# Weight units split in two instructions per engine, and root-mean-square norms with paired statistics, in a two-block transformer kernel

## What was changed

Each unit of weights is split by two instructions of half its tiles on ScalarE and two on VectorE, and TensorE waits for the half that its tile lies in. A stage's first products wait for four tiles of the transposed block at a time instead of eight. The root-mean-square norm behind a product (post norm) scales the statistics inside the square, adds the two halves in one instruction, multiplies the products by the gain in PSUM before the root is there, and then makes the scaling and the residual sum in one instruction. The norm in front of a stage (pre norm) takes its squares by halves, and, in g1, d and x, its gain is a row applied with the scaling, where it was a column applied tile by tile (eight instructions of 128 columns an engine) after the transposes; f3 keeps the columns.

```diff
+        def unit_halves(n):
+            _, tiles, cols = units[n]
+            return slice(0, tiles // 2 * cols), slice(tiles // 2 * cols, tiles * cols)
...
+            def take(u, t):
+                part = u, 2 * t // units[u][1]
+                if part not in split_seen:
+                    split_seen.add(part)
+                    e.wait_ge(*w_lo_full.at(part))
...
                 for t in range(tiles):
+                    take(u, t)
...
-            def x_ready(st, *blocks):
-                for b in blocks:
-                    e.wait_ge(*x_lo_full.at(((before[st], b), 1)))
+            def x_ready(st, b, q):
+                e.wait_ge(*x_lo_full.at(((before[st], b), q)))
...
-                    e.activation(w_hi[u % SPLIT_SLOTS][:, 0:tiles * cols], raw[u % RAW_SLOTS][:, 0:tiles * cols], ACT.Copy).then_inc(*w_hi_full.next(u))
+                    for k, sl in enumerate(unit_halves(u)):
+                        e.activation(w_hi[u % SPLIT_SLOTS][:, sl], raw[u % RAW_SLOTS][:, sl], ACT.Copy).then_inc(*w_hi_full.next((u, k)))
...
-                    turned_hi(xT, b, (st, b), KD, 0, (4, 5), pre_gain[pre_norms[st]] if st in pre_norms else None)
+                    turned_hi(xT, b, (st, b), KD, 0, (4, 5), pre_gain[pre_norms[st]] if st == "f3" else None)
...
-                    e.wait_ge(*dve_step.at((st, "out", b, 1)))
-                    e.activation(work[:, b, :], resid[:, b, :], ACT.Square, accum_out=stats[:, b, 0:1]).then_inc(*act_step.next((st, "pre squares", b)))
+                    for c in range(2):
+                        sl = slice(512 * c, 512 * c + 512)
+                        e.wait_ge(*dve_step.at((st, "out", b, c)))
+                        sq = e.activation(work[:, b, sl], resid[:, b, sl], ACT.Square, scale=D ** -0.5, accum_out=stats[:, b, c:c + 1])
...
-                    e.wait_ge(*w_hi_full.at(u))
-                    e.tensor_tensor(l, raw[u % RAW_SLOTS][:, 0:size], h.bitcast(F32), ALU.subtract).then_inc(*w_lo_full.next(u))
+                    for k, sl in enumerate(unit_halves(u)):
+                        h, l = w_hi[u % SPLIT_SLOTS][:, sl], w_lo[u % SPLIT_SLOTS][:, sl]
+                        e.wait_ge(*w_hi_full.at((u, k)))
+                        e.tensor_tensor(l, raw[u % RAW_SLOTS][:, sl], h.bitcast(F32), ALU.subtract).then_inc(*w_lo_full.next((u, k)))
...
+            def gained(st, b, c):
+                ps = half(closing[st][2] + 2 * b + c)
+                if b == 0 and c == 0:
+                    e.wait_ge(*gain_g_full.at(st))
+                e.tensor_tensor(ps, ps, gain_g[:, 512 * c:512 * c + 512], ALU.mult).then_inc(*dve_step.next((st, "gained", b, c)))
...
-                e.tensor_scalar(work[:, b, :], resid[:, b, :], s, None, ALU.mult).then_inc(*dve_step.next((st, "pre", b)))
+                for c in range(2):
...
+                        d = e.scalar_tensor_tensor(work[:, b, sl], resid[:, b, sl], s, gain_b[:, sl], op0=ALU.mult, op1=ALU.mult)
...
-                    e.tensor_tensor(s[:, 2:3], s[:, 0:1], s[:, 1:2], ALU.add).then_inc(*dve_step.next())
-                    own()
-                    power_ready(s[:, 2:3], k / D, RMS_EPS * k, (st, "mean", b))
+                    mean_of_halves(s, s[:, 2:3], RMS_EPS * post_norms[st][1] ** -2, (st, "mean", b))
+                    gained(st, b, 1)
                     e.wait_ge(*pool_step.at((st, "rsqrt", b)))
...
-                        e.scalar_tensor_tensor(wk[:, sl], half(closing[st][2] + 2 * b + c), s[:, 2:3], gain_g[:, sl],
-                                               op0=ALU.mult, op1=ALU.mult).then_inc(*dve_step.next((st, "freed", b, c)))
-                        own()
-                        e.tensor_tensor(row[:, sl], row[:, sl], wk[:, sl], ALU.add).then_inc(*dve_step.next((st, "out", b, c)))
+                        e.scalar_tensor_tensor(row[:, sl], half(closing[st][2] + 2 * b + c), s[:, 2:3], row[:, sl],
+                                               op0=ALU.mult, op1=ALU.add).then_inc(*dve_step.next((st, "freed", b, c), (st, "out", b, c)))
```

More of the change, by code:

```diff
@@ L136, in build_program @@
         stats = sbuf("stats", [P, NB, 32])
-        pre_names = ("ffn1_pre_g_2", "mix_pre_g_2", "mem_g_2", "xattn_pre_g_2", "ffn2_pre_g_2")
+        pre_names = ("ffn1_pre_g_2", "mem_g_2")
         pre_gain = {name: sbuf(f"cols_{name}", [P, KD]) for name in pre_names}
@@ L381, in clear @@
                     emptied[k] = []
[L383 to L387, removed]
+            def take(u, t):
[3 more added lines that the diff above has]
+                    e.wait_ge(*w_lo_full.at(part))
             def half_F(u, m, x, k0, bk):
-                w, (_, tiles, cols) = take(u), units[u]
+                w, (_, tiles, cols) = parts(u), units[u]
                 if m == 0:
@@ L399, in half_F, with rows @@
                     mm.then_inc(*psum_full.next(("unit", u)))
-            def rows(u, x, b, k0, psums, opens, closes, events, halves=(0, 1)):
-                w, (_, tiles, cols) = take(u), units[u]
+            def rows(u, x, b, k0, psums, opens, closes, events, halves=(0, 1), later=None):
+                w, (_, tiles, cols) = parts(u), units[u]
                 for c in halves:
@@ L408, in rows @@
                     for t in range(tiles):
+                        if later and t == 4:
+                            later()
+                        take(u, t)
                         for i, (ai, wi) in enumerate(PASSES):
@@ L435, in hand_on @@
                 elif st in pre_norms:
-                    turn(work[:, b, :], (st, b), (4, 5), KD, [[(dve_step, (st, "pre", b))]])
+                    turn(work[:, b, :], (st, b), (4, 5), KD, [[(dve_step, (st, "pre", b, c))] for c in range(2)])
                 else:
                     turn(resid[:, b, :], (st, b), (4, 5), KD, [[(dve_step, (st, "out", b, c))] for c in range(2)])
-            def x_ready(st, *blocks):
-                for b in blocks:
-                    e.wait_ge(*x_lo_full.at(((before[st], b), 1)))
+            def x_ready(st, b, q):
+                e.wait_ge(*x_lo_full.at(((before[st], b), q)))
             def ext_products(*keys):
@@ L459, in opening @@
                 u0 = first[st] if st != "x" else first[st] + 4
-                ready(0)
                 clear(0, 1)
                 for s in range(4):
+                    if s % 2 == 0:
+                        ready(0, s // 2)
                     if s == 3:
@@ L465, in opening @@
                     rows(u0 + s, x, 0, 2 * s, acc[0], s == 0, s == 3, [(st, "open", 0)] if s == 3 else [])
-                ready(1)
                 clear(2, 3)
                 for s in range(4):
+                    if s % 2 == 0:
+                        ready(1, s // 2)
                     rows(u0 + s, x, 1, 2 * s, acc[1], s == 0, s == 3, [("unit", u0 + s)] + [(st, "open", 1)] * (s == 3))
@@ L508, in ffn @@
                 for b in range(NB):
-                    x_ready(st, b)
+                    x_ready(st, b, 0)
                     clear(2 * b, 2 * b + 1)
@@ L515, in ffn @@
                             names.append((st, "gu"[k - 2], b))
-                        rows(u0 + k, xT, b, 0, [ps], True, True, names)
+                        rows(u0 + k, xT, b, 0, [ps], True, True, names, later=(lambda: x_ready(st, b, 1)) if k == 0 else None)
                         if b == 0 and k == 2:
@@ L563, in mixer_ac @@
                 clear(0, 1, 2, 3)
-                opening(st, xT, lambda b: x_ready(st, b), lambda: hand_on(before[st], 1), lambda c: act_step if c else dve_step)
+                opening(st, xT, lambda b, q: x_ready(st, b, q), lambda: hand_on(before[st], 1), lambda c: act_step if c else dve_step)
                 if st == "a0":
@@ L625, in mixer_b @@
                 st, m, u0 = "b", at["b"], first["b"]
-                opening(st, xT, lambda b: x_ready(st, b), lambda: hand_on(before[st], 1), lambda c: act_step)
+                opening(st, xT, lambda b, q: x_ready(st, b, q), lambda: hand_on(before[st], 1), lambda c: act_step)
                 for i in range(2):
@@ L808, in mixer_x @@
                 hand_on("d", 1)
-                opening(st, m.mT, lambda b: None, lambda: None, lambda c: dve_step)
-                x_ready(st, 0, 1)
+                opening(st, m.mT, lambda b, q: None, lambda: None, lambda c: dve_step)
+                for b in range(NB):
+                    x_ready(st, b, 1)
                 for what, n in order_x:
@@ L875, in hi_to @@
                     u = split[0]
-                    _, tiles, cols = units[u]
                     if u >= SPLIT_SLOTS:
@@ L907, in gather @@
                         e.wait_ge(*dve_step.at((before[st], "pre" if before[st] in pre_norms else "out", b)))
-                    e.activation(work[:, b, 512 * c:512 * c + 512], half(base + 2 * b + c), ACT.Square,
+                    e.activation(work[:, b, 512 * c:512 * c + 512], half(base + 2 * b + c), ACT.Square, scale=D ** -0.5 / post_norms[st][1],
```

(69 more changed lines are left out.)

## What the kernel has to compute

```python
def rms_norm_2(x, g):
    xf = x.astype(jnp.float32)
    y = xf * lax.rsqrt(jnp.mean(xf * xf, axis=-1, keepdims=True) + EPS)
    return (y * g.astype(jnp.float32)).astype(x.dtype)

# first block, layer i
h = layer_norm(DN_ALPHA * h + y, ln1_g[i], ln1_b[i])
h = layer_norm(DN_ALPHA * h + swiglu(h, ffn_w_gate_up[i], ffn_w_down[i]), ln2_g[i], ln2_b[i])

# second block
f = swiglu_2(rms_norm_2(h, ffn1_pre_g[l]), ffn1_w1[l], ffn1_w3[l], ffn1_w2[l])
h = h + 0.5 * rms_norm_2(f, ffn1_post_g[l])
u = rms_norm_2(h, mix_pre_g[l])
...
h = h + rms_norm_2(merged @ w_out[l], mix_post_g[l])
c = memory_cross_attention(rms_norm_2(h, xattn_pre_g[l]), rms_norm_2(mem, mem_g[l]), ...)
h = h + rms_norm_2(c, xattn_post_g[l])
f = swiglu_2(rms_norm_2(h, ffn2_pre_g[l]), ...)
h = h + 0.5 * rms_norm_2(f, ffn2_post_g[l])
```

## The kernel as it stood

| what | value |
|---|---|
| busy: TensorE products / VectorE / ScalarE | 1919.0 us (95%) / 1123.9 us (55%) / 882.1 us (44%) |
| mean DMA rate | 170 GB/s |
| mean granted TensorE clock, of full speed | 0.988 |
| boundary f3 to g1, 1290 to 1326 us: TensorE busy | 30.32 of 36 us, clock 0.92 |
| boundary g1 to d, 1494 to 1524 us: TensorE busy | 23.10 of 30 us, clock 0.96 |
| boundary d to x, 1688 to 1728 us: TensorE busy | 38.40 of 40 us, clock 0.96 |
| boundary x to g2, 1808 to 1838 us: TensorE busy | 23.31 of 30 us, clock 0.96 |
| end, 2006 to 2027 us: TensorE busy | 12.73 us |
| 280 to 320 us, inside an FFN: TensorE busy | 40.00 of 40 us |

### Its profile

One profiled execution on the slowest core, in us unless ns is written; L12 is line 12 of the kernel. 1 busy time (PEld: TensorE's weight loads), 2 busy tenths in 40 slices (PEclk: granted clock), 3 DMA queues, 4 the chain that ended last, 5 costly groups with the idle time before them and its releaser, 6 DMA issues.

```text
span 2026.5 us, 30090 instructions
## 1 busy us (share of the span) xinstructions
PE 1919.0 (95%) x13026; PEld 1742.0 (86%) x13026; DVE 1123.9 (55%) x1428; ACT 882.1 (44%) x1121; POOL 41.1 (2%) x62
## 2 busy tenths in 40 slices
PE   7999999979999988999999999999988998999998
PEld 5879997758998886998787999799977987889996
DVE  3665545546554666554555654555446757645453
ACT  3644443533443453443354444344435535544442
POOL 0000000000000000000000000000000000000000
PEclk9999999989999999999999999999999999999999
DMA  8636555434655642655663655466546325626552
GB/s 247 212 99 213 181 187 170 167 104 155 196 177 195 208 146 91 208 181 187 187 228 105 197 179 186 151 192 187 187 159 190 122 93 186 214 79 194 179 184 79
DMA packets 245961, 344.58 MB, mean 170 GB/s; under 512 B 9581, under 2 KB 211949, under 8 KB 245830
## 3 DMA queue, kind: packets, MB, share of 16 engines
q1 hardware_dynamic: 244816, 341.95, 52.2%
q10 hardware_dynamic: 918, 0.63, 0.1%
q0 software_dynamic: 96, 0.08, 0.0%
HBM read 341.51 MB, written 1.13 MB: 169 GB/s over the span
## 4 chain that ended last, share of the span: by engine, by line
PE 60%; DVE 8%; ACT 6%; issue 2%; DMA 2%; SPq 1%; POOL 1%; POOLq 0%; ACTq 0%
PE bank L396 32%; PE bank L410 24%; DVE w_lo L1268 4%; ACT w_hi L880 3%; DMA w_raw<-a_w_qkv 1%; PE bank L424 1%; PE bank L555 1%; ACT c_p L975 1%; DVE work L1356 0%; SPq L1875 0%; PE bank L545 0%; DVE resid L1359 0%; DMA w_raw<-c_w_qkv 0%; DVE resid L1344 0%; DVE stats L1316 0%
## 5 line engine op out<-in xcount | busy, mean ns | idle before, releaser
L1268 DVE TENSOR_TENSOR w_lo<-w_raw,w_hi 128x2048 fp32r<-128x2048 f32 (+1 forms) x309 | 698.7, 2262 | 649.8 <-ACT w_hi L880 649.1
L880 ACT ACTIVATE w_hi<-w_raw 128x2048 fp32r<-128x2048 f32 (+1 forms) x309 | 583.0, 1892 | 532.2 <-PE bank L396 239.9
L396 PE MATMUL bank<-xT_hi,w_hi 128*128 128x256 f32 x2496 | 713.1, 286 | 2.8 <-ACT b_silu_r L1079 2.8
L396 PE MATMUL bank<-xT_lo,w_hi 128*128 128x256 f32 x2496 | 707.3, 283 | 0.0
L396 PE MATMUL bank<-xT_hi,w_lo 128*128 128x256 f32 x2496 | 707.3, 283 | 0.0
L396 PEld LDWEIGHTS bank<-xT_hi,w_hi 128*128 128x128 f32 x2496 | 479.9, 192 | 13.0 <-issue 7.9
L396 PEld LDWEIGHTS bank<-xT_lo,w_hi 128*128 128x128 f32 x2496 | 480.0, 192 | 0.2
L396 PEld LDWEIGHTS bank<-xT_hi,w_lo 128*128 128x128 f32 x2496 | 479.9, 192 | 0.0
L410 PE MATMUL bank<-w_hi,xT_hi 128*128 128x256 f32 (+2 forms) x656 | 222.1, 339 | 30.4 <-DVE w_lo L1268 18.3
L410 PE MATMUL bank<-w_lo,xT_hi 128*128 128x256 f32 (+2 forms) x656 | 216.7, 330 | 0.0
L410 PE MATMUL bank<-w_hi,xT_lo 128*128 128x256 f32 (+2 forms) x656 | 216.5, 330 | 0.0
(11 more groups left out here) (274 smaller groups left out, 1786.4 us busy)
## 6 DMA issues: line engine op xcount, KB each, us to landing
w_raw<-ffn_w_gate_up SPq DMA_DIRECT2D x88, 1024.0 KB, 5.1
w_raw<-ffn_w SPq DMA_DIRECT2D x66, 1024.0 KB, 5.3
w_raw<-ffn_w_down SPq DMA_DIRECT2D x44, 1024.0 KB, 5.0
w_raw<-a_w_qkv SPq DMA_DIRECT2D x24, 1024.0 KB, 5.7
w_raw<-w_in SPq DMA_DIRECT2D x18, 1024.0 KB, 5.2
w_raw<-b_w_in SPq DMA_DIRECT2D x12, 1024.0 KB, 5.2
w_raw<-c_w_qkv SPq DMA_DIRECT2D x12, 1024.0 KB, 5.1
w_raw<-a_w_o SPq DMA_DIRECT2D x8, 1024.0 KB, 5.0
```

The costliest lines, as they stand in the source:

```text
L396: mm = e.matmul(ps[:, m, :], w[wi][:, t, m * P:(m + 1) * P], x[ai][:, k0 + t, :], start=t == 0 and i == 0, stop=t == tiles - 1 and i == 2)
L880: e.activation(w_hi[u % SPLIT_SLOTS][:, 0:tiles * cols], raw[u % RAW_SLOTS][:, 0:tiles * cols], ACT.Copy).then_inc(*w_hi_full.next(u))
L1268: e.tensor_tensor(l, raw[u % RAW_SLOTS][:, 0:size], h.bitcast(F32), ALU.subtract).then_inc(*w_lo_full.next(u))
```

## On the chip

Change in run time: -1.6%.

The changed kernel takes 2001.25 us in the median (1997.7 to 2002.9), beside 2033.51 us for the kernel before: a ratio of 0.984, with a 95% interval of 0.9824 to 0.9856. The profiled execution took 1997.7 us, the fastest of the four; that of the kernel before, with 2028.25 us, was also faster than all its timed runs.

A forecast was written before the change was run, and what follows sets the result against it. The prediction took TensorE to bound the kernel; about 13 us from norms, 6 from weight waits and 1 from four-tile waits, less 2 in the attention stages, made about 18 us: 2014 us, range 2004 to 2024.

The forecast's parts named there:

- What bounds the kernel: Whole kernel: TensorE, busy 95% of the span, is the bound; only its idle time at boundaries, attention stages and end is winnable.
- The norms: At four stage boundaries and the end: shorter norm chains win 4 to 5 us twice, 2, 0.5 and 1.5, about 13 us.
- two residual sums: On each block's chain behind a post norm: two sums of 0.69 us go, about 1.4 us saved.
- a square by halves: On each block's norm chain: squares by halves take about 0.5 us off the 1.06.
- eight gain copies: On each block's norm chain: eight copies, 2.17 us, become two plain ones of about 1.1; VectorE's follow them.
- waits by four tiles: At TensorE's waits for a stage's transposed block: waiting for four tiles at a time wins 1 us more.
- The units: At TensorE's 18.3 us of waits for low parts of weights: halves make tiles ready sooner, winning a third, 6 us.
- the attention stages: There the added ScalarE and VectorE instructions, mostly hidden in idle time elsewhere, cost an allowed 2 us.
- The price of the instructions: In every weight unit: halving costs ScalarE about 0.2 us more and VectorE about 0.1, mostly hidden in earlier idle time.
- The strongest rival: The 309 units' added instructions delay softmax and norms beyond the gain, about 2040 us; slower by over 0.3%: chance 0.05.

## Afterwards

### Why the prediction was right in its direction and wrong in its size

**The main cause.** The kernel became 32 us faster because TensorE's idle time fell by 33 us, from 107.5 to 74.6 us, and the larger part of that is the split of the weight units in halves. Added alone to the kernel before, it took the time from 2032.8 to 2008.2 us, and the idle time to 86.7 us. The new norms alone, with the tiles kept where they lay, took the time from 2033.6 to 2023.0 us. The two sum to 35 us, and the changed kernel with the tiles in their old place took 1995.9 us, 37 less than before. The forecast's 18 us stand against these 37; that it came nearer is luck, since the tiles that the change moved, which it did not see, cost time (below).

**What bounds the kernel: right.** The forecast said that TensorE bounds it and that only its idle time can be won. In the FFNs' gate and up products nothing moved (97.91 us for 816 products before and after). The busy time is not quite fixed, though: the place of the tiles and the clock moved it (below).

**The norms: right in mechanism, a little high.** The forecast summed 13 us at the four boundaries and the end, from two residual sums of 0.69 us, a square by halves and eight gain copies of 2.17 us that become two, and 1 us for waits by four tiles. The boundaries' idle time fell by 13.2 us with the whole change, of which the units have a part; the norms and the four-tile waits alone, with the tiles in their old place, gave 10.5 us. In that kernel the waits for a pre-normed block fell from 10.8 to 4.2 us and for its low part from 4.8 to 0.6, but those for the low parts of weights rose from 18.3 to 25.1: TensorE waits less for the norms and more for the next unit, which the forecast did not count. The new chain at the boundary from x to g2 shows the terms (start us, us, instruction, changed kernel):

```profile
1789.58 1.41 DVE L1389 SCALAR_TENSOR_TENSOR resid<-bank,stats,resid 128x512 f32<-128x512 f32 x2
1790.36 0.63 ACT L929 ACTIVATE work<-resid 128x512 f32<-128x512 f32 x1 [1.64 <-DVE resid L1389]
...
1792.60 1.42 DVE L1358 SCALAR_TENSOR_TENSOR work<-resid,stats,gain_b 128x512 f32<-128x512 f32 x2 [0.66 <-POOL stats L1809]
...
1795.49 1.08 ACT L903 ACTIVATE xT_hi<-bank 128x512 fp32r<-128x512 f32 x2 [2.55 <-PE bank L434]
```

Scaling and residual sum now take 1.41 us for both halves, and the copies 1.08 us instead of 2.17. The gain's multiplication moved to the scaling, which takes 1.42 us for two halves where it took 0.75 without the gain.

**The units: the step that failed.** The forecast took a third of the 18.3 us that TensorE waits for low parts, 6 us, and counted 2 us against it for the attention stages, where ScalarE and VectorE have more instructions: 4 us in all, where the units alone gave 24.7. With the units alone, the waits for low parts fell by 11.1 us (18.3 to 7.2). In the attention stages the sign was wrong: the waits for the softmax fell by 6.9 us (13.8 to 6.9). VectorE and ScalarE work in program order, and where a unit is done sooner, the softmax behind it can start sooner; with TensorE waiting for whole units again and only the instructions halved, the softmax waits were as short, 7.4 us. The two together are 18.0 of the 20.8 us of idle time that the units took off. The forecast read only the wait that names the weights. The chain of waits before has the two steps of a unit and the softmax in turn (stage c: start us, us):

```profile
713.73 1.81 ACT w_hi L880
715.56 2.29 DVE w_lo L1268
718.23 1.19 ACT c_p L975 x5
```

The gain has two parts. With halved instructions but TensorE waiting for the whole unit the kernel took 2016.0 us, against 2032.2 us with whole instructions and the same norms, and 13.9 us less idle time: VectorE subtracts the first half while ScalarE works on the second (it starts 1.09 us after ScalarE, where it was 1.99). With TensorE's start on the first half the time goes on from 2016.0 to 2001.3 us. Of this step 8.7 us are idle time; the rest goes with a granted clock of 0.991 against 0.985, and is not shown to come from the start.

**The price of the instructions: too high.** 0.2 us a unit was forecast for ScalarE, read from a square of 1024 columns; 28 us more busy time over 309 units is 0.09 us. One half takes 1.04 us, which is the forecast's size (2 x 1.04 - 1.89 = 0.19), but two in a row overlap in the profile (a pair at the start of g2 takes 2.01 us). VectorE's 0.1 us, for which the forecast named no row, came out as 0.07. The strongest rival, added instructions that delay the softmax and the norms up to 2040 us, fell: the waits for the softmax became shorter.

**What was not seen: the place of the tiles.** The norms' gains became rows, three small tiles went, and all tiles behind them moved by 96 bytes. The closing products of each of six FFNs then took 60.44 instead of 59.05 us. Three unused tiles put back in that place restored the 59.05 us, and the kernel took 1995.9 us instead of 2001.3; with the norms alone it took 2023.0 us with the three tiles and 2032.2 without, a difference of 9.2 us. The Trainium skill, "SBUF — State Buffer", section "Operand start alignment", calls the alignment of an operand's start a matter of legality and says that its runs timed nothing; these runs show that the place of an operand is a matter of speed here. Why these addresses are slower was not tried.

**What was not seen: the clock.** The granted clock fell to 1.2 GHz for a while behind the boundary from x to g2 in the kernel before (busy us and count of each engine; granted clock behind them):

```profile
1829.00:1836.00 7.00, 3.01 (x25) 2.59 (x23) 4.86 (x6) 4.31 (x9) 0.55 (x1) 0.98 0.75 247
1836.00:1842.00 6.00, 5.60 (x26) 5.60 (x27) 2.49 (x10) 2.69 (x6) 0.00 (x0) 0.50 0.58 175
1843.00:1849.00 6.00, 6.00 (x52) 6.00 (x51) 1.92 (x1) 2.90 (x2) 0.00 (x0) 1.00 0.00 0
```

26 products in 6 us at the lower level, 52 at 2.4 GHz. Before, TensorE had been idle for 4.0 of the 7 us from 1829 to 1836 us; in the changed kernel it idles for 1.6 us in the boundary's 30, and the clock there stays at 1.00. The Trainium skill, "TensorE: Matmul & The Clock Gate", section "What's actually happening", names these two levels and has the array fall back after idleness; the rows agree. The forecast's terms were idle times alone.

Over the whole kernel the clock's part shows in the busy time: the groups of the FFNs' closing products sum to 620.5 us before and 628.3 us after, so it should have grown by 7.8 us, and it grew by 2.3. The 5.5 us left over go with a clock of 0.991 against 0.988. By this reckoning the 30.6 us between the two profiled spans are 32.9 us less idle time, 7.8 more for the shifted tiles and 5.5 less for the clock. That the shorter idle time raised the clock is not shown. The changed kernel with the tiles in their old place is idle just as little (74.2 us), and its clock was 0.986. A part of the difference lies in stage d, where its clock fell although TensorE was idle for no longer (9.6 of 160 us) than in the changed kernel (12.5 us). The first line is the kernel with the old places, the second the changed one:

```profile
1500.00:1660.00 160.00, 150.36 (x1145) 141.81 (x1145) 108.19 (x232) 82.11 (x144) 1.21 (x3) 0.96 0.43 140
1503.00:1663.00 160.00, 147.46 (x1153) 138.19 (x1151) 111.64 (x235) 83.73 (x146) 1.21 (x3) 1.00 0.46 149
```

This term varies from one execution to the next: the mean granted clock of the kernel before was 0.981 to 0.988 over its executions, which took 2028 to 2036 us, and that of the changed kernel 0.988 to 0.991. Where the two meet, at 0.988, the times are 2028.25 and 2002.9 us, a difference of 25 us. So up to some 7 of the 32 us may be the clock of these executions, by one pair of them; why it was higher in the changed kernel stays open.

### What to carry to other kernels

Where one engine prepares an operand for a second and the second for a third, split the unit before looking for faster instructions: the next engine starts sooner (here 1.09 us after the first instead of 1.99), and so may work that only stands behind the unit in the same queues, so count the waits of all work in those queues and not only the wait that names the unit. Compare the granted clock of the executions before putting a rest of some microseconds down to the change: ten executions of one of these kernels took 2028 us at a clock of 0.988 and 2037 us at 0.982. After a change that adds or drops a small tile, compare the rate of untouched instructions; if it moved, put the old addresses back before judging the rest.

### What was not expected of the hardware

A shift of tiles by 96 bytes in SBUF changes how fast TensorE runs products of the same shape. The product group of the FFNs' closing (128 x 512, three passes) in the changed kernel:

```profile
L420 PE MATMUL bank<-w_hi,f_hT_hi 128*128 128x512 f32 x352 | 139.8, 397 | 0.0
L420 PE MATMUL bank<-w_hi,f_hT_lo 128*128 128x512 f32 x352 | 139.6, 396 | 0.0
L420 PE MATMUL bank<-w_lo,f_hT_hi 128*128 128x512 f32 x352 | 139.5, 396 | 0.0
```

and with the old places:

```profile
L422 PE MATMUL bank<-w_hi,f_hT_lo 128*128 128x512 f32 x352 | 138.7, 394 | 0.0
L422 PE MATMUL bank<-w_lo,f_hT_hi 128*128 128x512 f32 x352 | 138.0, 392 | 0.0
L422 PE MATMUL bank<-w_hi,f_hT_hi 128*128 128x512 f32 x352 | 137.0, 389 | 0.0
```

The three passes differ from each other in the old places and hardly in the new ones. The difference is 2 to 8 ns a product, about 8 us over the 1584 products of this form in the six FFNs. Not every product of this width slowed: the attention's output products (`a_oT`), 25.3 us for the 64 of a low pass, took as long before and after.
